# An encoder step on 8 cores: a third sample-gate chunk placed before the SSM outputs, and the squares of eight frame tiles summed on TensorE

## The edit

The squares of tiles 0 to 3 are no longer folded on VectorE: TensorE reduces all eight blocks of each. Those of tiles 4 to 7 are folded once, and TensorE reduces four blocks. Tiles 8 to 15 stay as they were. These sums stand in TensorE's order one or two tiles behind the projection, tile 7 comes ahead of the bias row, the second modulation part (ada 8 to 15) is loaded one tile later, and VectorE's list is reordered around it. In the second half, gs2 is projected with gs0 and gs1 ahead of the outputs, gs3 takes its place in the second attention turn, both weights are loaded ahead of the eight loads of the output matrices, and GpSimd splits gs2 before its products of the scan.

```diff
--- before.py
+++ after.py
@@ -57,7 +57,9 @@
 NRAW = 5
 NX = 5
 NUT = 4
+NBLOCK = 8
 LAG = 3
+NFULL = 4
 WIDE = (0, 1, 2, 3, 4, 5, 6, 9, 10, 11, 12)
 NPAIR = 6
 AHEAD = 4
@@ -74,23 +76,23 @@
 
 
 
-AFTER_DENSE = ("q3", "ga0", "ga2", "ga3", "gs0", "gs1", "gs2", "gs3", "gs3", "out0_2", "out0_4", "out0_6", "c0", "c1", "c2", "c3")
+AFTER_DENSE = ("q3", "ga0", "ga2", "ga3", "gs0", "gs1", "gs3", "gs3", "gs3", "out0_2", "out0_4", "out0_6", "c0", "c1", "c2", "c3")
 
 
 def loads():
 
     seq = [("ada", i) for i in range(8)] + [("cols", t) for t in range(3)]
     for t in range(3, NTILE):
-        if t < 7:
-            seq += [("ada", 2 * t + 2), ("ada", 2 * t + 3)]
         seq.append(("cols", t))
+        if 4 <= t < 8:
+            seq += [("ada", 2 * t), ("ada", 2 * t + 1)]
     ada = 16
     for name in DENSE:
-        if name == "gs2":
-            seq += [(x, i) for i in range(4) for x in ("intra", "cout")]
         if name == "out0_0":
             seq += [("glu", i) for i in range(4)]
         seq.append(("dense", INDEX[name]))
+        if name == "gs3":
+            seq += [(x, i) for i in range(4) for x in ("intra", "cout")]
         for _ in range(AFTER_DENSE.count(name)):
             seq += [("ada", ada), ("ada", ada + 1)]
             ada += 2
@@ -148,7 +150,7 @@
 
     frames = lambda *ts: [(f"u{t}", ("u_out", t + 1)) for t in ts]
     sums = lambda g: [(f"ms{g}", ("ms_set", g + 1))]
-    uses += frames(0, 1, 2, 3, 4, 5) + sums(0) + frames(6) + [("brow", ("bias_set", 1))] + sums(1) + frames(7)
+    uses += frames(0, 1) + sums(0) + frames(2, 3, 4, 5) + sums(1) + frames(6) + frames(7) + [("brow", ("bias_set", 1))]
     uses += [(f"bp{n}", ("xin_set", n + 1)) for n in range(8)]
     uses += [(f"tz{m}_{g}", ("kt_set", 2 * m + g + 1)) for m in range(4) for g in range(2)]
     uses += frames(8, 9) + sums(2) + inputs(0) + frames(10) + states(0) + frames(11) + inputs(1)
@@ -159,10 +161,10 @@
     uses += [("q1", ("cos_part", 3)), ("q2", ("cos_part", 4)), ("q3", ("cos_part", 5))]
     uses += inputs(3) + states(3) + [(f"ga{i}", ("gate", i + 1)) for i in range(4)]
     scores = lambda t: [(f"s{t}_{j}", ("exped", 4 * t + j + 1)) for j in range(4)]
-    uses += scores(0) + [("gs0", ("gate", 5)), ("gs1", ("gate", 6))] + [(f"y{a}", ("gelu", a + 1)) for a in range(8)]
+    uses += scores(0) + [("gs0", ("gate", 5)), ("gs1", ("gate", 6)), ("gs2", ("gate", 7))] + [(f"y{a}", ("gelu", a + 1)) for a in range(8)]
     for t in range(4):
-        if t in (1, 2):
-            uses.append((f"gs{t + 1}", ("gate", 6 + t)))
+        if t == 1:
+            uses.append(("gs3", ("gate", 8)))
         uses += [(f"pt{t}_{a}", ("pt_dve" if a % 2 else "pt_act", 2 * t + a // 2 + 1)) for a in range(4)]
         uses += scores(t + 1) if t < 3 else []
         uses.append((f"o{t}", ("mixed_a", t + 1)))
@@ -307,7 +309,7 @@
                   "gscale_set w_rounded x_rounded c_stored kt_set k_stored kv_loaded x_loaded su_out "
                   "glu_parts conv_in c_copied tanh_g mean rstd x_turned x_tilde sin_part cos_part ms_set "
                   "rstd_set scanned im_parts gate_b conv_step prep_dve bias_set bias_step re_parts g_lo "
-                  "row_max c_set prep_pool den rden glu_gate tail_set gated ada_act ada_dve ada_turned x_summed mask_loaded masks_set v_copied y_picked y_chosen")
+                  "row_max c_set prep_pool den rden glu_gate tail_set gated ada_act ada_dve ada_turned x_summed mask_loaded masks_set halved blocks_read v_copied y_picked y_chosen")
         E = {name: sem(name) for name in events.split()}
         A_POWERS = 4 + 3 * 6
         ANGLES, STATE, TABLES, B_POWERS, KT_DONE = 2, 3, 4, 5, 6
@@ -353,6 +355,12 @@
 
             return (E["su_used"], int(name[1]) + 1) if name in ("u0", "u1", "u2") else filled(used_by_pe(name))
 
+        def tile_read(t):
+
+            if t >= NBLOCK:
+                return E["x_summed"], t - NBLOCK + 1
+            return filled(f"ms{t // 4}") if t % 4 == 3 else (E["blocks_read"], t - t // 4 + 1)
+
         def ada_done(i):
 
             return E["ada_used"], i // 2 + 1
@@ -416,7 +424,7 @@
                 if kind == "ada":
                     sp.wait_ge(*ada_done(i))
                 elif kind == "cols":
-                    sp.wait_ge(E["x_summed"], i + 1)
+                    sp.wait_ge(*tile_read(i))
                 elif kind == "dense":
                     sp.wait_ge(E["split"], i + 1)
                 elif kind == "glu":
@@ -529,11 +537,25 @@
                     mm = three(o, (xh[:, k, :], xl[:, k, :]), (wh, wl), k == 0, k == KT - 1)
                 mm.then_inc(fills(f"u{t}"), 1)
 
+            def block_squares(t):
+
+                j, x2 = t % 4, kt8(slot(("cols", t)))
+                o = bank(f"ms{t // 4}") if j else take(pe, f"ms{t // 4}")
+                if t < NFULL:
+                    pe.wait_ge(E["x_squared"], t + 1)
+                else:
+                    pe.wait_ge(E["halved"], t + 1 - NFULL)
+                last_ = (KT if t < NFULL else KT // 2) - 1
+                for k in range(last_ + 1):
+                    mm = pe.matmul(o[:, j:j + 1], x2[:, k, :], ones[:, 0:1], start=(k == 0), stop=(k == last_),
+                                   skip_group_check=True)
+                mm.then_inc(*((fills(f"ms{t // 4}"), 1) if j == 3 else (E["blocks_read"], 1)))
+
             def mean_squares(g):
 
                 o = take(pe, f"ms{g}")
                 for j in range(4):
-                    pe.wait_ge(E["x_summed"], 4 * g + j + 1)
+                    pe.wait_ge(E["x_summed"], 4 * g + j + 1 - NBLOCK)
                     mm = pe.matmul(o[:, j:j + 1], sumsq[:, j, :], ones[:, 0:1], start=True, stop=True,
                                    skip_group_check=True)
                 mm.then_inc(fills(f"ms{g}"), 1)
@@ -783,21 +805,28 @@
             for n in range(4):
                 ada_pair(n)
             ada_turn(0)
-            for t in range(3):
-                frames_tile(t)
+            frames_tile(0)
+            frames_tile(1)
+            block_squares(0)
+            frames_tile(2)
+            block_squares(1)
+            frames_tile(3)
+            block_squares(2)
             ada_pair(4)
-            frames_tile(3)
+            frames_tile(4)
+            block_squares(3)
             ada_pair(5)
-            frames_tile(4)
+            frames_tile(5)
+            block_squares(4)
             ada_pair(6)
-            frames_tile(5)
-            mean_squares(0)
             ada_pair(7)
             frames_tile(6)
+            block_squares(5)
             ada_turn(1)
+            frames_tile(7)
+            block_squares(6)
             bias_row()
-            mean_squares(1)
-            frames_tile(7)
+            block_squares(7)
             for n in range(8):
                 b_powers(n)
             for m in range(4):
@@ -846,10 +875,11 @@
             project("gs0")
             ada_pair(13)
             project("gs1")
+            project("gs2")
             outputs()
             for t in range(4):
-                if t in (1, 2):
-                    project(f"gs{t + 1}")
+                if t == 1:
+                    project("gs3")
                 turn_probs(t)
                 if t < 3:
                     scores(t + 1)
@@ -1065,7 +1095,7 @@
 
             def set_inputs():
 
-                act.wait_ge(E["x_summed"], 7)
+                act.wait_ge(*tile_read(6))
                 for n in range(8):
                     if n == 4:
                         act.wait_ge(E["c_set"], 1)
@@ -1085,7 +1115,7 @@
 
             def set_toeplitz():
 
-                act.wait_ge(E["x_summed"], 4)
+                act.wait_ge(*tile_read(3))
                 for n in range(8):
                     m, gg = n // 2, n % 2
                     act.wait_ge(*filled(f"tz{m}_{gg}"))
@@ -1096,7 +1126,7 @@
 
             def load_own():
 
-                act.wait_ge(E["x_summed"], WIDE[-1] + 1)
+                act.wait_ge(*tile_read(WIDE[-1]))
                 act.dma_start(xw, t_in["xw"]).then_inc(E["xw_loaded"], 16)
                 act.wait_ge(E["c_stored"], 64)
                 for dst, src in ((kc, t_in["k_cache"]), (v_sb[:, 5, :], t_in["v_cache"]), (rope, t_in["rope"])):
@@ -1229,13 +1259,15 @@
                     gather(2)
             round_to("gs1", 0)
             exps(0)
+            round_to("gs2", 0)
             gate_tanh("gs0", 4)
             gate_tanh("gs1", 5)
+            round_to("gs3", 0)
+            gate_tanh("gs2", 6)
             gelus()
             for t in range(4):
-                if t in (1, 2):
-                    round_to(f"gs{t + 1}", 1 if t == 1 else 0)
-                    gate_tanh(f"gs{t + 1}", 5 + t)
+                if t == 1:
+                    gate_tanh("gs3", 7)
                 if t == 2:
                     gather(3)
                 turned(t)
@@ -1431,7 +1463,7 @@
             rotate(4)
             split_to("ga2", 0)
             add_turned(3)
-            split_to("gs1", 0)
```

(34 more changed lines are left out.)

## The program it belongs to

```python
def rms_norm(x, g):
    return x * lax.rsqrt(jnp.mean(x * x, axis=-1, keepdims=True) + EPS) * g

mod = c @ w_ada[layer] + b_ada[layer]
shift, scale, gate = jnp.split(mod[:, None, :], 3, axis=-1)
h = rms_norm(x, norm_g[layer]) * (1.0 + scale) + shift
q, k, v, g_a, u, g_s = jnp.split(h @ w_in_even[e], EVEN_SPLITS, axis=-1)
o_a = attention(rope(q), rope(k), v)
o_s, hT_re, hT_im = ssm_branch(u, ...)            # scan, output matrices, gelu, GLU
mixed = jnp.concatenate([o_a * silu(g_a), o_s * silu(g_s)], axis=-1)
x = x + gate * (mixed @ w_out_even[e])
```

## The kernel as it stood

| what | value |
| --- | --- |
| time, median of 3 runs | 591.15 us (590.45 to 592.13) |
| the profiled execution | 585.96 us |
| its span, slowest core | 584.2 us |
| busy: TensorE, VectorE, GpSimd, ScalarE | 83%, 60%, 47%, 36% of the span |
| share of TensorE in the chain that ended last | 54% |
| 70 to 80 us: TensorE, VectorE busy; granted clock | 6.57, 9.82 us; 0.96 |
| 80 to 90 us: TensorE, VectorE busy; granted clock | 6.16, 9.69 us; 0.53 |
| 90 to 100 us: TensorE, VectorE busy; granted clock | 10.00, 9.83 us; 1.00 |
| load of a frame tile behind the bias row, issue to landing | 7.4 us, median of 4 |
| first load behind modulation pair 12 issued | 301.52 us |

### Profiler output for the unedited kernel

One profiled execution on the slowest core, in us unless ns is written; L12 is line 12 of the kernel. 1 busy time (PEld: TensorE's weight loads), 2 busy tenths in 40 slices (PEclk: granted clock), 3 DMA queues, 4 the chain that ended last, 5 costly groups with the idle time before them and its releaser, 6 DMA issues.

```text
span 584.2 us, 8925 instructions; the slowest of 8 cores (574.8 to 584.2 us)
## 1 busy us (share of the span) xinstructions
PE 484.6 (83%) x3481; PEld 400.0 (68%) x3483; DVE 350.3 (60%) x643; ACT 211.8 (36%) x394; POOL 276.3 (47%) x184
## 2 busy tenths in 40 slices
PE   2499858799789869988896969789969599999793
PEld 0176635578668647877655837578849499999793
DVE  6599899952584794496168055544237235544923
ACT  2352340653122535421331354334425425334330
POOL 4143341523537265686405030024764768788771
PEclk9999979597979969977857999679979799999997
DMA  7994844777951175424322716126861857545402
GB/s 228 296 314 125 235 57 112 206 148 137 237 144 38 54 202 185 149 108 146 144 96 85 219 70 216 62 84 214 288 256 36 270 182 255 183 158 177 126 1 75
DMA packets 39502, 92.29 MB, mean 158 GB/s; under 512 B 11220, under 2 KB 18164, under 8 KB 39316
## 3 DMA queue, kind: packets, MB, share of 16 engines
q1 hardware_dynamic: 31200, 81.06, 43.3%
q10 hardware_dynamic: 8260, 10.66, 8.1%
HBM read 81.57 MB, written 5.88 MB: 150 GB/s over the span
## 4 chain that ended last, share of the span: by engine, by line
PE 54%; DVE 20%; POOL 7%; DMA 6%; issue 6%; ACT 3%; SPq 1%; ACTq 1%; POOLq 0%; DVEq 0%
PE banks L516 12%; PE banks L517 11%; PE banks L518 11%; POOL pair L1354 3%; DMA raw<-in_ada 3%; PE banks L613 3%; PE banks L878 3%; DVE hl L1747 3%; PE banks L747 2%; PE banks L500 2%; DMA u_rows<-in_cols 2%; PE banks L585 2%; DVE ssm L1690 2%; DVE ts L1740 2%; PE banks L715 2%
## 5 line engine op out<-in xcount | busy, mean ns | idle before, releaser
L1354 POOL TENSOR_TENSOR pair<-raw,pair 128x1024 fp32r<-128x1024 f32 x66 | 159.7, 2439 | 131.6 <-ACT pair L927 131.6
L516 PE MATMUL banks<-hh,pair 128*128 128x264 f32 (+2 forms) x496 | 150.7, 304 | 17.4 <-POOL pair L1354 7.3
L517 PE MATMUL banks<-hl,pair 128*128 128x264 f32 (+2 forms) x496 | 147.0, 296 | 0.0
L518 PE MATMUL banks<-hh,pair 128*128 128x264 f32 (+2 forms) x496 | 146.5, 295 | 0.0
L516 PEld LDWEIGHTS banks<-hh,pair 128*128 128x128 f32 x496 | 97.6, 197 | 34.1 <-POOL pair L1354 12.9
L518 PEld LDWEIGHTS banks<-hh,pair 128*128 128x128 f32 x496 | 97.7, 197 | 0.8
L517 PEld LDWEIGHTS banks<-hl,pair 128*128 128x128 f32 x496 | 97.6, 197 | 0.6
L927 ACT ACTIVATE pair<-raw 128x1024 fp32r<-128x1024 f32 x66 | 67.8, 1053 | 34.2 <-DMA raw<-in_dense 28.6
L500 PE MATMUL banks<-raw,vecs 128*2 128x512 f32 x192 | 31.7, 740 | 24.6 <-DMA raw<-in_ada 24.5
L516 PE MATMUL banks<-pair,hh 128*128 128x512 f32 (+1 forms) x80 | 32.8, 410 | 0.0
L517 PE MATMUL banks<-pair,hh 128*128 128x512 f32 (+1 forms) x80 | 31.9, 399 | 0.0
(11 more groups left out here) (265 smaller groups left out, 943.3 us busy)
## 6 DMA issues: line engine op xcount, KB each, us to landing
raw<-in_dense SPq DMA_DIRECT2D x66, 512.0 KB, 4.4
raw<-in_ada SPq DMA_DIRECT2D x48, 512.0 KB, 5.8
u_rows<-frames_mem ACTq DMA_DIRECT2D x16, 256.0 KB, 5.0
raw<-ssm_scratch SPq DMA_DIRECT2D x8, 512.0 KB, 4.7
raw<-in_cols SPq DMA_DIRECT2D x5, 512.0 KB, 9.5
u_rows<-in_cols SPq DMA_DIRECT2D x4, 512.0 KB, 12.5
late<-in_fold SPq DMA_DIRECT2D x4, 512.0 KB, 10.1
late<-in_cols SPq DMA_DIRECT2D x4, 512.0 KB, 7.4
```

Source lines behind the costliest of these rows:

```text
L516: pe.matmul(o, ah, bh, start=first_, stop=False)
L517: pe.matmul(o, ah, bl, start=False, stop=False)
L518: return pe.matmul(o, al, bh, start=False, stop=last_)
L1354: pool.tensor_tensor(lo, slot(("dense", n)), hi.bitcast(F32), ALU.subtract)\
```

## Timing with the edit

The kernel now needs 0.75% less time.

The changed kernel takes 586.68 us in the median of 20 runs, against 590.53 us for the kernel before in 20 runs taken beside them. The ratio is 0.9925, with a 95% interval from 0.9903 to 0.9947: about 4.4 us faster. The profiled execution took 584.75 us.

The account below looks back on a forecast made before the run. Up to about 101 us TensorE and VectorE were taken as close to full, from 300 to 365 us TensorE as waiting for others. 591.15 less 1 (first stretch) less 4 (second) gave about 586 us, range 582 to 591.

Parts of the forecast that it names:

- The wait in the second turn goes: Second attention turn: TensorE's 5.11 us wait before the 4.3 us projection disappears.
- 9.4 us off TensorE's path behind the outputs, 1.5 us given back in the third turn: Attention turns: 5.11 us wait and 4.3 us projection leave TensorE's path; third turn then waits 1.5 us for probabilities.
- The split ahead of the products delays the outputs: Before the outputs: GpSimd's 2.4 us split moves its products from 306.44 to near 310 us, outputs some 4 us late.
- The first stretch gains about 1 us: Up to about 101 us: 0 to 2 us gained, 1 in the sum, with the bias row at about 4.9 us.
- What holds the first stretch: First stretch: root of tiles 4 to 7 waits for the last block sum, loads from tile 9 for the bias row.
- The slower case: Late third-chunk load slips outputs 10 us, not 4; low-clock bias row loses 5: about 597 us; slower had chance 0.12.

## Looking back

### Why the prediction was right, and where its steps missed

The forecast was 586 us, 5 us faster, 4 of them from the second stretch (the attention turns, about 300 to 365 us) and 1 from the first (up to about 101 us). The time came out at 586.68 us against 590.53. The main cause of the gain is that the third gate chunk's weights are rounded and split before GpSimd's products of the scan, and loaded early enough for that, instead of being rounded behind the exponentials of the second attention turn. That takes away TensorE's 5.11 us wait in that turn and lets the projection behind it run at the full clock. With both chunks loaded and rounded early, the third split early too, and both projections left in their old places, the kernel took 585.73 us (ratio 0.9916, 0.9886 to 0.9947), as good as the whole change (0.9925, 0.9903 to 0.9947). With the squares part alone it took 590.02 us (ratio 1.0015, 0.9988 to 1.0042). No run shows whether the third chunk early would do by itself, with the fourth left late.

That the total fits so well is in part luck. The delay of the outputs came out 1.7 us smaller than forecast, the first stretch gained nothing instead of 1 us, and the first scores came 1.4 us late in the median; these misses nearly cancel.

- **The wait in the second turn goes.** Right. From the end of the outputs to the last probabilities the median core takes 31.9 us instead of 39.8.
- **9.4 us off TensorE's path behind the outputs, 1.5 us given back in the third turn.** The net was right, 7.9 us, but the share was misread. The forecast took the 5.11 us wait and the whole 4.3 us projection behind it as gone, since the chunk's projection moved into the wait before the outputs. The move is worth almost nothing: with both projections left in the turns that stretch takes 32.3 us, with one of them moved ahead 31.7. In the third turn, where a projection of 3 us left, 4.96 us shrank to 3.83, since 1.8 us of waits for the softmax came up in its place, and the three groups behind it took 1.6 us more at the lower clock (granted clock 0.67 against 0.91 in those 5 us), of which shorter waits in the fourth turn gave 1.05 us back. The 7.5 us that the early weights give by themselves are the 5.11 us wait and the projection behind it. That had run at the lower clock (granted clock 0.50 at its start) for 5.2 to 5.5 us on six cores and 4.3 us on two, and takes 3.1 us on every core once the wait is gone: a gain of 2.1 to 2.4 us on six cores and 1.3 us on two.
- **The split ahead of the products delays the outputs.** Right in kind, too large at 4 us: from the end of the scan to the outputs it took 9.05 us on every core before and takes 11.1 us on four cores now, 11.6 us on two and 12.8 us on two, which is 2.3 us more in the median. The forecast had the products start some 3.6 us late (near 310 instead of 306.44 us). They start 2.1 us behind the end of the scan on four cores and 3.0 to 3.7 us on the others; before they started with it. The term that was too large is the load of the third chunk: the forecast left it 5 us (310 less the issue at 301.5, 1.1 us of rounding and 2.4 us of split), and ScalarE, which waits for it on every core, can round 3.3 to 3.6 us after its issue on four cores and 4.0 to 5.0 us after it on the other four.
- **The first stretch gains about 1 us.** It gained nothing: 113.5 us against 113.2 at the start of the Toeplitz rows. The forecast took the bias row at 4.9 us once the clock is up. It took 7.11 us at a granted clock of 1.00. The step that failed is taking the mean clock of 80 to 90 us (0.53) for the clock of the whole row: in the kernel before the row ran from 83.84 us, the granted clock was 0.50 until 89 us and 1.00 from 90 us on, and the median of its 16 products is 592 ns in both kernels. The rest was read rightly: the root then waits for the last sum behind the bias row and starts at 97.66 us (forecast: 96), against 98.19.
- **What holds the first stretch.** The forecast named both, the root of tiles 4 to 7 and the load of tile 9, but not that ScalarE meets them one behind the other at about the same time. ScalarE's list has a frame copy (needs the root) and then the rounding of tile 9 (needs the load, which needs the bias row). With the root 6 us earlier, ScalarE waited 5.7 us for the load and the Toeplitz rows stayed at 113.7 us; with the loads of tiles 9 and 10 freed alone they came at 112.2; with both at 107.2, and that kernel took 579.28 us beside 594.59 for the kernel before (ratio 0.9692, 0.9603 to 0.9781). The 11 us taken off VectorE and the 6.55 us wait taken off TensorE could bring nothing, since neither was the last to come there.
- **The slower case.** It had the third chunk's load landing late, at a price of 10 us instead of 4 before the outputs, and a bias row at the low clock. The second was not seen. The first came in a mild form: on four of eight cores the split started 0.2 to 1.2 us behind the end of the scan, as the load had only just landed, and their outputs came 0.5 to 1.7 us later than on the others. What was not foreseen is a wait of 4.13 us for the last modulation weights on one of eight cores, whose Toeplitz rows then started at 120.0 us:

```profile
79.41 1.89 PE L508 MATMUL banks<-raw,vecs 128*2 128x512 f32 x8 [4.13 <-DMA raw<-in_ada]
```

That is the price of loading the second modulation part later: on that core its last loads are issued from 67.9 us on, TensorE asks for them 7 us later, and the last lands after 11 us. That core was the slowest of its execution. With the squares part alone one core waited 1.12 us there, and with the loads of tiles 9 and 10 freed one core 4.49 us.

### What to carry to other kernels

Before moving work into an engine's idle time, look at where that work stands now: if it fills a wait there, moving it gives little (here at most 0.6 of 3 us), and what helps is to have its inputs ready. When an engine with a fixed list stops for two things one behind the other, find the second before removing the first: here one alone gave nothing, the other 1.3 us and both together 6.3 us. An operation slipped ahead of a critical one on the same engine costs up to its length even where that engine was idle shortly before, and more where its own input comes late: here a split of 2.4 to 2.9 us cost 2.1 to 3.7 us, as it began at most 0.4 us before the products could have started, and on half of the cores behind that.

### What the runs showed of the hardware that was not expected

The bias row took 9.86 us where the stretch had a mean clock of 0.53, and 7.11 us at 1.00. The source view of that line (shortest, median and longest in ns), before and after, both on core 4:

```profile
L546 PE MATMUL banks<-late,mod x16: 592/592/1223, 83.8 to 93.1; 128*128 128x512 f32 x16
```

```profile
L568 PE MATMUL banks<-late,mod x16: 592/592/676, 89.4 to 95.9; 128*128 128x512 f32 x16
```

A product at the lower clock takes up to 1,223 ns, one at the full clock 592. But the clock was back before half of them had run (granted clock 0.50 until 89 us, 0.82 in the microsecond from there, 1.00 from 90 us), so that the low mean of the stretch belongs to its idle part and to the first few products.

GpSimd's split and VectorE's work beside it slow each other. VectorE's product with cos_t on 128x608 took 0.79 us on one core and 2.79 us on another of the same execution, where it ran against GpSimd's split:

```profile
304.15 2.79 DVE L1738 TENSOR_TENSOR ssm<-ssm,cos_t 128x608 f32<-128x608 f32 x1
306.86 2.10 DVE L1739 TENSOR_TENSOR ssm<-ssm,sin_t 128x608 f32<-128x608 f32 x1
```

```profile
306.86 0.79 DVE L1738 TENSOR_TENSOR ssm<-ssm,cos_t 128x608 f32<-128x608 f32 x1
307.57 0.78 DVE L1739 TENSOR_TENSOR ssm<-ssm,sin_t 128x608 f32<-128x608 f32 x1
308.39 7.44 DVE L1744 TENSOR_TENSOR late<-ssm 64x528 f32<-64x528 f32 x4
```

The first pair is core 4 of the changed kernel, with the split from 303.73 to 306.29 us; the other three rows are core 1, where the split ran from 307.70 to 310.60 us and the four operations that follow took 7.44 us instead of 5.30. In both the operation that started second is the longer one: on core 4 VectorE's product, which ends 0.65 us behind the split; on core 1 the split itself, 2.90 us, which started 0.13 us behind VectorE's second product, and that product kept its 0.78 us. By the Trainium skill, "GPSIMD Engine Reference", section "Specifications", GpSimd shares its SBUF interfaces with VectorE and the two contend when the VectorE operation has two SBUF inputs. These products have two, and the trace agrees: 2.79 us beside the split, 0.79 us without it.
